# Both key chunks of the delta rule projected as seven half products over 320 rows each, with the row sums made on GpSimd

**Trace summary.** The page is one execution under the profiler, slowest core; times in us unless marked ns, Lnnn a source line. Parts: engine busy times, 40 slices in busy tenths (PEclk is TensorE's granted clock), DMA queues, the critical chain, the costliest instruction groups (busy, mean ns, idle before and its releaser), DMA issues.

```text
span 1025.2 us, 13371 instructions
## 1 busy us (share of the span) xinstructions
PE 992.2 (97%) x5205; PEld 724.2 (71%) x5205; DVE 589.5 (58%) x1253; ACT 298.1 (29%) x768; POOL 120.3 (12%) x169
## 2 busy tenths in 40 slices
PE   7999999999999999899999999999999899999997
PEld 2447666454665576877988888888999656566786
DVE  3656645898965489677388323431765665453113
ACT  3053110201122345531301134113410466454011
POOL 4010000030300152100052110200000200010001
PEclk8999999999999999899999999999999899999999
DMA  9662554120232200100051304720501100000102
GB/s 280 215 186 88 178 164 152 40 83 1 82 93 83 82 2 0 42 2 21 6 181 68 119 1 124 228 72 2 163 28 56 56 1 1 0 1 1 42 1 103
DMA packets 68421, 78.10 MB, mean 76 GB/s; under 512 B 2699, under 2 KB 64134, under 8 KB 68359
## 3 DMA queue, kind: packets, MB, share of 16 engines
q1 hardware_dynamic: 63810, 68.96, 21.4%
q0 software_dynamic: 2432, 7.56, 2.3%
q10 hardware_dynamic: 2117, 0.73, 0.3%
HBM read 73.74 MB, written 3.51 MB: 75 GB/s over the span
## 4 chain that ended last, share of the span: by engine, by line
PE 83%; DVE 13%; ACT 2%; issue 1%; DMA 1%; ACTq 0%; POOLq 0%; DVEq 0%; POOL 0%
PE ps L1362 74%; PE ps L1566 4%; PE ps L1392 2%; DVE phase L2265 2%; PE ps L1960 1%; DVE xreg L2605 1%; DMA phase<-in_hyena_sin_freq 1%; DVE phase L2613 1%; ACT phase L1295 1%; DVE phase L2530 1%; DVE phase L2537 1%; DVE pad L2530 1%; DVE pad L2537 1%; DVE phase L2267 1%; PE ps L1402 0%
## 5 line engine op out<-in xcount | busy, mean ns | idle before, releaser
L1362 PE MATMUL ps<-hT,wring 128*128 128x128 f32 (+4 forms) x1088 | 262.7, 400 | 0.0
L1362 PEld LDWEIGHTS ps<-hT,wring 128*128 128x128 f32 x1088 | 162.1, 191 | 95.3 <-issue 89.4
L1362 PE MATMUL ps<-phase 128*128 128x256 f32 (+4 forms) x760 | 208.1, 421 | 9.4 <-ACT phase L877 3.4
L1362 PEld LDWEIGHTS ps<-phase 128*128 128x128 f32 (+1 forms) x760 | 128.3, 191 | 77.4 <-issue 51.4
L1362 PE MATMUL ps<-wring,mix 128*128 128x256 f32 x560 | 122.1, 379 | 0.8 <-DVE mix L2883 0.8
L1362 PEld LDWEIGHTS ps<-wring,mix 128*128 128x128 f32 x560 | 105.9, 190 | 15.8 <-DVE mix L2883 1.6
L1362 PE MATMUL ps<-phase,hT 128*128 128x256 f32 (+3 forms) x336 | 78.8, 391 | 0.8 <-ACT phase L1340 0.8
L1362 PEld LDWEIGHTS ps<-phase,hT 128*128 128x128 f32 x336 | 60.5, 190 | 16.6 <-issue 11.4
L1566 PE MATMUL ps<-ident,phase 128*128 128x128 f32 x400 | 52.5, 285 | 4.3 <-DVE mix L2718 3.0
L1362 PE MATMUL ps<-hT,phase 128*128 128x64 f32 (+4 forms) x276 | 55.8, 345 | 0.0
L1566 PEld LDWEIGHTS ps<-ident,phase 128*128 128x128 f32 x400 | 48.0, 149 | 10.2 <-issue 3.5
(11 more groups left out here) (384 smaller groups left out, 1282.7 us busy)
## 6 DMA issues: line engine op xcount, KB each, us to landing
wring<-in_mod_w SPq DMA_DIRECT2D x24, 1024.0 KB, 5.2
wring<-in_even_in_w SPq DMA_DIRECT2D x16, 1024.0 KB, 7.6
wring<-in_odd_in_w SPq DMA_DIRECT2D x5, 1024.0 KB, 9.3
phase<-in_odd_in_w SPq DMA_DIRECT2D x4, 1024.0 KB, 7.4
wring<-in_odd_out_w SPq DMA_DIRECT2D x4, 1024.0 KB, 5.1
wring<-in_even_out_w SPq DMA_DIRECT2D x3, 1024.0 KB, 9.3
xreg<-in_x_sample SPq DMA_DIRECT2D x1, 2048.0 KB, 15.0
xreg<-in_x_sample POOLq DMA_DIRECT2D x1, 2048.0 KB, 11.2
```

The lines of the kernel that those rows point to most:

```text
L1362: return nc.tensor.matmul(o, l, r, start=first, stop=last)
```

**Starting point.**

| | before |
|---|---|
| median of 3 runs | 1025.97 us |
| profiled execution, its own time | 1027.1 us |
| profiled execution, span | 1025.2 us |
| PE (TensorE) busy | 992.2 us, 97% |
| DVE (VectorE) busy | 589.5 us, 58% |
| ACT (ScalarE) busy | 298.1 us, 29% |
| POOL (GpSimd) busy | 120.3 us, 12% |
| mean granted TensorE clock | 0.985 |

**Task.**

```python
def even_mixer(h, p, s0_f, s0_b):
    z = h @ p['in_w']
    zq, zk, zv, za, zb, zg, hv, h1, h2, hg = split_cols(z, EVEN_SPLITS)
    oa, s_f, s_b = gdn_branch(zq, zk, zv, za, zb, zg, p['gdn_conv_w'], ...)
...
def gdn_branch(zq, zk, zv, za, zb, zg, conv_w, a_log, dt_bias, norm_g, s0_f, s0_b):
    qkv = jax.nn.silu(depthwise_conv(jnp.concatenate([zq, zk, zv], axis=-1), conv_w).astype(jnp.float32))
    q, k, v = split_cols(qkv, (GDN_QK_W, GDN_QK_W, GDN_W))
```

**Patch.** The two key chunks (`in_k0`, `in_k1`) are projected by `project_seven`. The seven-product functions take the bank fill, the buffers and the semaphore as arguments; the key chunks have buffers of their own. The row sums for them are formed a second time, on GpSimd, after the spectra of the second transform are done; the weight sums and the additions into `pad` are put into VectorE's list, the copies of the first product into ScalarE's. A key chunk now has seven fills in the list of banks instead of three.

```diff
-         ("in_k0", 3), ("cumsum", 1), ("tr_q", NT), ("in_k1", 3), ("in_v0", 3), ("tr_k", NT),
+         ("in_k0", 7), ("cumsum", 1), ("tr_q", NT), ("in_k1", 7), ("in_v0", 3), ("tr_k", NT),
...
+        KEYS = (2, 3)
+        seven_f = [hy_rows[n] for n in SEVEN] + [qkv_f[j] for j in KEYS]
...
+            A11, A12, A21, A22 = [hT[:, 4 * k:4 * k + 4, HALF * r:HALF * r + HALF] for r in range(2) for k in range(2)]
+            S1, S2, S3, S4 = key_mixed
+            pool.wait_ge(Y_ready, 6)
+            nc.gpsimd.tensor_tensor(S1, A21, A22, ALU.add).then_inc(key_mixed_ready, 1)
+            pool.wait_ge(key_mixed_ready, 1)
+            nc.gpsimd.tensor_tensor(S2, S1, A11, ALU.subtract).then_inc(key_mixed_ready, 1)
+            pool.wait_ge(key_mixed_ready, 2)
+            nc.gpsimd.tensor_tensor(S4, A12, S2, ALU.subtract).then_inc(key_mixed_ready, 1)
+            nc.gpsimd.tensor_tensor(S3, A11, A21, ALU.subtract).then_inc(key_mixed_ready, 1)
...
             silu_rows(qT, cm[:, 0, :, :], 12)
-            take_rows(qkv_f[2], 8)
+            copy_even_first(qkv_f[2], key_temps, False)
...
             take_turned(start["tr_q"], q_tm)
-            take_rows(qkv_f[3], 9)
+            copy_even_first(qkv_f[3], key_temps, True)
...
             project_qkv(1)
-            project_qkv(2)
+            project_seven(qkv_f[2], key_mixed, key_wsum, key_mixed_ready)
...
             turn_cm(start["tr_q"], qT, 4, toks)
-            project_qkv(3)
+            project_seven(qkv_f[3], key_mixed, key_wsum, key_mixed_ready)
...
             convolve_qkv(0)
+            sum_even_chunk(qkv_f[2], key_wsum)
             take_modulation(LATE[10])
             convolve_qkv(1)
             take_modulation(LATE[11])
             gate_factors(0)
+            add_even_middle(qkv_f[2], key_temps)
+            sum_even_chunk(qkv_f[3], key_wsum)
+            add_even_last(qkv_f[2], key_temps)
             convolve_qkv(2)
             f = start["cumsum"]
             wait_full(dve, f)
...
             tt(gsm[:, KDF, :, :], gsm[:, TOT, :, :], gsm[:, CS, :, :], ALU.subtract).then_inc(scal_ready, 1)
+            add_even_middle(qkv_f[3], key_temps)
+            add_even_last(qkv_f[3], key_temps)
             convolve_qkv(3)
```

More of the change, by code:

```diff
@@ L307, in program @@
         even_first, even_second, even_third = [view(27400 + HALF * n, HALF) for n in range(3)]
+        even_temps = [even_first, even_second, even_third]
+        key_mixed = [view(12800 + 4 * HALF * n, 4, HALF) for n in range(4)]
+        key_wsum = [view(17920 + 512 * n, 4, P) for n in range(4)]
+        key_temps = [view(19968 + HALF * n, HALF) for n in range(3)]
         YP = xreg[:, 0:NT * 512].rearrange("p (t n) -> p t n", t=NT)
@@ L428, in program @@
         even_middle_ready = sem("even_middle_ready")
+        key_mixed_ready = sem("key_mixed_ready")
         cm_ready = sem("cm_ready")
@@ L527, in chunk_halves, with even_quarters @@
             return wa[:, 0:4, :], wb[:, 0:4, :], wa[:, 4:8, :], wb[:, 4:8, :]
-        def even_quarters(n):
-            w = wchunk(chunk_of[hy_last[n]])
+        def even_quarters(f):
+            w = wchunk(chunk_of[f + 6])
             return w[:, 0:4, 0:P], w[:, 0:4, P:2 * P], w[:, 4:8, 0:P], w[:, 4:8, P:2 * P]
@@ L567, in chunk_list @@
             for j, f in enumerate(qkv_f):
-                lst.append((even, (Q0, K0, V0)[j // 2] + WC * (j % 2), WC, f + 2))
+                lst.append((even, (Q0, K0, V0)[j // 2] + WC * (j % 2), WC, f + (6 if j in KEYS else 2)))
                 if j == 1:
@@ L987, in take_turned, with copy_even_first @@
                     nc.scalar.activation(dst[:, t, :], bank(f0 + t), ACT.Copy).then_inc(free(f0 + t), 1)
-            def copy_even_first(n):
-                f = hy_rows[n]
+            def copy_even_first(f, temps, reused):
                 wait_full(act, f)
-                if n > SEVEN[0]:
-                    wait_drained(act, hy_rows[n - 1] + 5)
-                nc.scalar.activation(even_first, bank(f)[:, 0:HALF], ACT.Copy).then_inc(free(f), 1)
+                if reused:
+                    wait_drained(act, seven_f[seven_f.index(f) - 1] + 5)
+                nc.scalar.activation(temps[0], bank(f)[:, 0:HALF], ACT.Copy).then_inc(free(f), 1)
             for n in range(5):
                 if n in SEVEN:
-                    copy_even_first(n)
+                    copy_even_first(hy_rows[n], even_temps, n > SEVEN[0])
                     take_modulation_rows(LATE[2 * n])
@@ L1537, in even_product, with project_seven @@
                 ins.then_inc(full(f), 1)
-            def project_seven(n):
-                wait_chunk(pe, chunk_of[hy_last[n]])
-                X, W, V, Z, V2, X2, Z2 = [hy_rows[n] + i for i in range(7)]
+            def project_seven(f, sums, wsums, sums_ready, pair=()):
+                wait_chunk(pe, chunk_of[f + 6])
+                X, W, V, Z, V2, X2, Z2 = [f + i for i in range(7)]
                 A11, A12, A21, A22 = [hT[:, 4 * k:4 * k + 4, HALF * r:HALF * r + HALF] for r in range(2) for k in range(2)]
-                B11, B12, B21, B22 = even_quarters(n)
-                T1, T2, T3, T4 = even_wsum
-                S1, S2, S3, S4 = even_mixed
+                B11, B12, B21, B22 = even_quarters(f)
+                T1, T2, T3, T4 = wsums
+                S1, S2, S3, S4 = sums
                 even_product(X, B11, A11)
-                turn_modulation(waiting.pop())
-                pe.wait_ge(even_mixed_ready, 4)
-                pe.wait_ge(even_wsum_ready, 4 * (n - SEVEN[0]) + 4)
+                if waiting:
+                    turn_modulation(waiting.pop())
+                pe.wait_ge(sums_ready, 4)
+                pe.wait_ge(even_wsum_ready, 4 * seven_f.index(f) + 4)
                 even_product(W, T2, S2)
                 even_product(V, T3, S3)
-                gather_modulation(LATE[2 * n])
+                if pair:
+                    gather_modulation(pair[0])
                 even_product(Z, T1, S1)
                 even_product(V2, T4, A22)
-                turn_modulation(LATE[2 * n])
+                if pair:
+                    turn_modulation(pair[0])
                 even_product(X2, B21, A12)
                 even_product(Z2, B22, S4)
-                gather_modulation(LATE[2 * n + 1])
-                waiting.append(LATE[2 * n + 1])
+                if pair:
+                    gather_modulation(pair[1])
+                    waiting.append(pair[1])
             def turn4(f, src):
@@ L1604, in _ @@
             gather_ab()
-            project_seven(1)
+            project_seven(hy_rows[1], even_mixed, even_wsum, even_mixed_ready, LATE[2:4])
             turn_ab()
-            project_seven(2)
+            project_seven(hy_rows[2], even_mixed, even_wsum, even_mixed_ready, LATE[4:6])
             turn_hyena(0)
-            project_seven(3)
-            project_seven(4)
+            project_seven(hy_rows[3], even_mixed, even_wsum, even_mixed_ready, LATE[6:8])
+            project_seven(hy_rows[4], even_mixed, even_wsum, even_mixed_ready, LATE[8:10])
             turn_hyena(1)
@@ L2248, in convolve @@
             def convolve(f, width, w0, b0, dst, m0):
-                if f in [hy_rows[n] for n in SEVEN]:
+                if f in seven_f:
                     for last in (f + 4, f + 5, f + 6):
@@ L2285, in sum_even_rows, with sum_even_chunk @@
                 tt(S4, A12, S2, ALU.subtract).then_inc(even_mixed_ready, 1)
[L2287 to L2294, removed]
+            def sum_even_chunk(f, wsums):
+                B11, B12, B21, B22 = even_quarters(f)
+                T1, T2, T3, T4 = wsums
+                before = seven_f.index(f)
+                if before and wsums is even_wsum or before > len(SEVEN):
+                    wait_full(dve, seven_f[before - 1] + 4)
+                wait_chunk(dve, chunk_of[f + 6])
                 tt(T3, B22, B12, ALU.subtract).then_inc(even_wsum_ready, 1)
                 tt(T1, B12, B11, ALU.subtract).then_inc(even_wsum_ready, 1)
-                dve.wait_ge(even_wsum_ready, done + 2)
+                dve.wait_ge(even_wsum_ready, 4 * before + 2)
                 tt(T2, B22, T1, ALU.subtract).then_inc(even_wsum_ready, 1)
-                dve.wait_ge(even_wsum_ready, done + 3)
+                dve.wait_ge(even_wsum_ready, 4 * before + 3)
                 tt(T4, B21, T2, ALU.subtract).then_inc(even_wsum_ready, 1)
@@ L2307, in add_rows, with add_even_middle, add_even_last @@
                 ins.then_inc(signal, 1)
-            def add_even_middle(n):
-                X, W, V, Z, V2, X2, Z2 = [hy_rows[n] + i for i in range(7)]
+            def add_even_middle(f, temps):
+                X, W, V, Z, V2, X2, Z2 = [f + i for i in range(7)]
+                first_, second_, third_ = temps
                 wait_drained(dve, X)
                 wait_full(dve, W)
-                tt(even_second, bank(W)[:, 0:HALF], even_first, ALU.add).then_inc(free(W), 1)
+                tt(second_, bank(W)[:, 0:HALF], first_, ALU.add).then_inc(free(W), 1)
```

(25 more changed lines are left out.)

**Forecast.** TensorE was taken to set the pace around the change. Cheaper products, minus 4.3 us, and new waits, plus 6.5 to 7 us, gave about 2.4 us slower: 1028.3 us, between 1023.7 and 1030.5, 98% within 2%.

**Effect.** About level: a run takes 0.25% more time than it did.

The changed kernel takes 1029.23 us, the median of 7 runs, against 1026.73 us for the kernel before, timed with it: a ratio of 1.0025, 95% interval [1.0014, 1.0036], 2.5 us slower. One of the seven runs of the kernel before took 2650.35 us and is left out of the ratio. The profiled execution has a span of 1027.2 us (its own time 1029.05 us) against 1025.2 us. TensorE is busy 989.9 us instead of 992.2 us: it has less to do, and the program ends later.

A forecast was written before the change was run, and what follows sets the result against it.

The forecast's parts named there:

- products alone, both chunks: Both key chunks on TensorE: the products alone give back 4 to 4.5 us.
- first chunk waits for its weight sums: First key chunk: its weight sums come from VectorE 1 to 2 us too late.
- second chunk's third product waits for the bank: Second key chunk: TensorE's stop at the third product, for the bank of the decays' sums, grows to about 5 us.
- Products are cheaper by about 2 us a chunk: Key chunks on TensorE: 56 instructions take 15.0 to 15.6 us against 17.4 us, about 2 us less each.
- The bank of the decays' sums becomes a wait of TensorE: Second key chunk: with seven fills the third product lands in this bank, emptied only after VectorE's 8.3 us convolution.
- GpSimd's row sums make VectorE some 5 us late: As the spectra end: four GpSimd sums last some 15 us and hold VectorE up by an estimated 5 us.
- the rival that was named: VectorE's operations that read PSUM hardly suffer beside GpSimd; only the 3 us stop remains, about 1024 us.
- VectorE needs about 4 us beyond the end of the first chunk's products: Between key chunks: VectorE adds up first-chunk products and forms second-chunk weight sums, ending about 4 us after the products.
- A stop costs its length: TensorE's waits in both key chunks: counted in the sum at 6.5 to 7 us, with no clock term.
- Were VectorE on time, a 3 us stop and a net gain of 2 us would be left, 1024 us: Second key chunk, VectorE not held up: TensorE stops some 3 us and a net gain of 2 us is left.
- The forecast for the other side: Strongest way to the other side: VectorE hardly held up, only the 3 us stop remains, about 1024 us.

**Why the prediction was right.**

The main cause: TensorE had to wait for a PSUM bank that VectorE emptied too late. The third product of the second key chunk takes over the bank that held the decays' sums, and VectorE copied these out only behind an 8.3 us convolution. In the kernel before the third fill of that chunk took over the same bank, but it came after two fills of 7.0 us, 7.4 us after the bank was free; the half products reach it after 4.3 us. TensorE was idle there for 4.4 us, the product came 4.6 us late, and TensorE ran at its low clock for part of the next 6 us. With nothing changed but that copy, moved ahead of the convolution, the kernel took 1022.25 us instead of 1029.23 us and was 4.7 us faster than the kernel before.

The sum, from the traces of both kernels, from the start of the first key chunk to the end of the second: 37.75 us before, 40.71 us after, 2.96 us more.

| term | forecast | measured |
|---|---|---|
| products alone, both chunks | -4 to -4.5 us | -4.5 us (17.63 to 15.40 us without row sums; 17.31 to 15.08 us with the copy ahead) |
| first chunk waits for its weight sums | +1 to +2 us | +1.1 us (16.48 against 15.40 us) |
| second chunk's third product waits for the bank | about +5 us | +4.6 us |
| low clock behind that wait | not forecast | +1.8 us (16 instructions in 6.1 instead of 4.3 us) |
| sum | about +2.4 us | +3.0 us |

The forecast of 2.4 us and the measured 2.5 us are closer than the terms behind them, and that is luck: without the low clock the measured terms add up to +1.2 us. The term that was left out, 1.8 us, was made up in part by two waits that were forecast at 6 to 7 us and measured 5.7 us, and in part by what came behind the stretch.

- **Products are cheaper by about 2 us a chunk.** Right: 2.2 us each.
- **The bank of the decays' sums becomes a wait of TensorE.** Right, in place and nearly in size; the trace names the copy as what released the third product. The reason given, that seven fills bring this bank to the third product, is not what changed: three fills did so too, 10.5 us later.
- **GpSimd's row sums make VectorE some 5 us late.** Right: 5.3 us. VectorE's first step behind the sums began at 294.5 us instead of 288.9 us, and 0.25 us of that was there ahead of the change. The way there was partly off: the sums took 12.8 us and not 15 us, and only VectorE's operations with both inputs in SBUF were slow (2.67 instead of 0.69 us), while those that read a PSUM bank took their usual 0.68 us. This was the condition of the rival that was named, and it came true, but the rival did not: four operations with both inputs in SBUF were enough to make VectorE 5.3 us late. The Trainium skill says of this (SBUF — State Buffer, "SBUF: two separate sides") that the two engines share one pair of ports, held for a whole instruction, and that a VectorE operation with two SBUF inputs has to wait for it where a GpSimd operation that reads SBUF started first. The trace agrees: each slow operation ended some 0.55 us behind the end of a GpSimd operation.
- **VectorE needs about 4 us beyond the end of the first chunk's products.** Mis-sized: 2.9 us, from 323.8 to the convolution's start at 326.7 us, and 0.9 us without the row sums. With the convolution of 8.3 us, the copies of 0.4 us and the 7.1 us that TensorE had to fill, these give the stops of 4.6 and 2.6 us within 0.1 us. The forecast's own 4, 8.3 and 7 us give a stop of 5.3 us, so its 3 us for a VectorE on time did not follow from them, although it came near.
- **A stop costs its length.** This was put at no more than the wait, and it is the term that was missing. After 4.4 us of standing still the granted clock was 0.61 in the next 3 us, a mix of the levels of 1.2 and 2.4 GHz, and 16 instructions took 1.8 us longer. With the idle time filled by repeated work, the clock stayed at 1.00 and the kernel took 1026.72 us. The Trainium skill names the same two levels and puts the lower one down to an idle TensorE (TensorE: Matmul & The Clock Gate, "What's actually happening"). The trace agrees, with 7 instructions in 3 us at a granted clock of 0.61 and 13 at 1.00.
- **Were VectorE on time, a 3 us stop and a net gain of 2 us would be left, 1024 us.** The stop was right, the gain was not borne out: without the row sums the third product came 2.6 us late, the low clock behind it cost another 1.8 us, and the two chunks together gained 0.1 us. That kernel took 1025.32 us, 0.3 to 2.3 us less than the kernel before, so the times alone do not exclude 2 us. The forecast for the other side, about 1024 us, lacks the same term.

The two chunks lost 3.0 us and the runs say 2.5 us. In the profiled executions the changed kernel is 3.2 us behind at 363 us, 3.7 us from 440 to 775 us and 2.3 us from 855 us on. Between 800 and 820 us TensorE stands still at times in both kernels, and its granted clock was 0.83 before and 0.91 after. That this is chance is argued, not shown.

**What to carry to other kernels.**

A change that makes the fills of PSUM banks shorter or more numerous brings later fills to their banks earlier or to other banks. Before it is made, look up for each fill behind it which earlier one had its bank, who empties that, what stands ahead of that in the emptying engine's list, and how much time there is to spare; here 7.4 us to spare became a wait of 4.6 us with the same two fills on the same bank. A short copy that frees a bank belongs ahead of long work in an in-order engine; here one moved block turned a loss of 2.5 us into a gain of 4.7 us. Count a stop of TensorE with the low clock behind it: stops that delayed the next product by 2.6 and 4.6 us cost 1.8 us more each.

**What the runs showed of the hardware that was not expected.**

An idle time of 2.4 us was enough for the clock to fall in the kernel without row sums (0.54 granted in the 3 us behind it), while the idle time of 0.5 us in the first key chunk of the changed kernel left the 24 instructions behind it at 0.27 us each. And VectorE's operations with one input in PSUM ran at full speed beside GpSimd: one took 0.68 us with a GpSimd operation under way from 282.76 to 285.98 us.
